# Reordering the start of an eight-core encoder layer: input tiles held behind weight slabs, and several items moved along a hand-written schedule

## The chip, the cores and the metric

The kernel runs on the eight cores of one Trainium2 chip, and every core runs the same program on its own part of the batch. The cores don't exchange data. The metric is the device time of the slowest core in microseconds (us), as the median of several executions. Cores 0 to 3 lie on one die, cores 4 to 7 on the other.

## What is computed

Each core handles one prompt sequence of 2048 rows and four short sample sequences of 16 rows each (64 rows), through one encoder layer with 1024 channels:

```
h   = rmsnorm(x)
z   = h @ w_in  -> q (8 heads x 64) | k (2 x 64) | v (2 x 64) | u (512 pooling channels)
a   = sliding-window attention (window 128, chunks of 64), with sinks and a relative bias
m   = trailing mean pooling of u (windows 2/4/8/16 on 4 channel groups) minus u, then w_pool, scale
x  += rmsnorm(concat(a, m) @ w_out)
x  += rmsnorm(SwiGLU(rmsnorm(x)))          # 2816 hidden channels
x  += sigmoid(x @ w_ple_gate) * (p @ w_ple)
```

For a sample, the pooling window also reaches back into 15 cached rows of u (`state_pool`, 4 x 15 x 512 on a core), and the attention into 128 cached rows of k and v. The newest rows of k, v and u are outputs as well.

## The kernel before

**Tiles, slots, steps.** Rows go in tiles of 128 (0 to 15 for the prompt, tile 16 for the 64 sample rows). Two tiles make a slot, whose normed and transposed rows lie in `hT`. The first half of the kernel is one loop of 41 steps (`for n in range(STEPS)`), written out on every engine: four steps for a slot (`i, cc = n // 4, n % 4`). Step n computes the scores of attention item n (64 queries; items 32 to 35 are the samples), and finishes items started two and three steps earlier (`LAG = 2`). In between, the same steps hold the projections of the next slot (`proj`, `v_rows`), the pooling map (`pool_map`), the rows of `w_out` (`w_out_rows`, `WO_AT`), and the norm of later tiles: `SQ1_AT` says at which step a tile's sum of squares is taken (ScalarE, `row_squares`, L893), `HB1_AT` at which its rows are scaled (GpSimd `rstd`, then ScalarE `norm_rows`, L902), and `TR1_AT` at which TensorE transposes them (`norm_transposes`, L444) and VectorE writes them to `hT` (`norm_cols`, L1186). Engines take their instructions in the written order, so the place of a line in the step is the schedule; semaphores hold an engine until its operands are there.

**Step n on VectorE** starts with the reciprocals of item n - 1, which need the exponentials of ScalarE (`exps`, L966), and `biased_max(n)` (L1270 to L1278), which needs the scores. ScalarE can do the exponentials of item n only after that, and GpSimd the product `normalise(n)` one step later.

**Before the loop.** GpSimd issues the four slabs of `w_in` (`ld_wA[0..3]`, 1.3 MB each as f32 in memory, bf16 in SBUF). SyncE issues the rows of tiles 0, 1, 2 and 3 at once, 0.5 MB each, waits for the last slab, and issues tiles 4 to 6, the pooling weights and the cached pooling rows `spx`. From tile 7 on, it waits for `d_wpl`, which VectorE sets in step 3. TensorE projects slot 0 by slabs: `first_slot(kp)` needs slab kp. Tiles 2 and 3 are normed and transposed between `first_slot(1)` and `first_slot(2)`; VectorE does the scaling of tiles 0 to 3 itself (`first_rows`, L1194). Between `first_slot(2)` and `first_slot(3)` stand two f32 products that turn a table read back from memory (`Hk`) into the attention bias (L786); VectorE copies them to `bias` and clears two columns before `scores(0)` (L538) may start. The `proj` calls (L459) of slot 1 start in step 1.

**Cached pooling rows.** In step 5 `sample_caches` transposes `spx` with 16 f32 products against an identity, each 15 rows deep and 15 columns wide (L597), then the cached keys `ckb` in 4 products (L604); ScalarE's copy of the latter stands ahead of `exps(5)`.

**PSUM banks** go round by `next(ring)`: whoever takes a bank waits for the reader of what it held.

**The end of the loop.** `v_rows(15)` and, at step 27, `v_rows(16)` (L500) give the V rows of the last tiles, `last_u_rows` follows at step 28. From step 30 on the first chunks of the feed-forward's gate and up products for tiles 0 to 2 (`gate_up(0, c)`, L653 and L660) are mixed into the steps; `GU_AT` lists them, `EARLY` is their number, and `half_tanh` and `times_both` finish them. The other chunks up to 21 follow the loop, then `down` (L676) with its weights in three parts, `wd_a`, `wd_b`, `wd_c` (`load_down`, L1521). After that the kernel is gate, up, down and the last products for five more groups of tiles.

## Time and profile before

| | |
|---|---|
| time before, median of 3 runs | 806.57 us (806.07 to 807.82) |
| profiled execution, its own time | 807.5 us |
| its slowest core's span (core 3) | 805.7 us |
| spans of the eight cores | 799.3 to 805.7 us |
| TensorE busy | 770.8 us (96%) |
| VectorE, ScalarE, GpSimd busy | 341.6 us (42%), 288.1 us (36%), 211.5 us (26%) |
| chain that ended last | TensorE 70% of the span, DMA 2%, VectorE 1%, ScalarE 1% |

In the rows, PE is TensorE's matmuls, PEld its weight loads, DVE VectorE, ACT ScalarE, POOL GpSimd and SP SyncE. A row of the timeline has the start, the time that the merged group took, engine, line, operation, tiles, and in brackets how long the engine had been idle and what it waited for. An f32 product is recorded as two instructions. Span and time of an execution differ by what lies around the span, here 1.8 us.

### The profile page before, as it was taken

What the parts mean: (1) busy time and instruction counts of PE and PEld (TensorE: products, weight loads), DVE (VectorE), ACT (ScalarE), POOL (GpSimd) and SP (SyncE); (2) the same over time, 40 slices, a digit from 0 to 9 for tenths busy, and PEclk for the clock granted to TensorE, in tenths of its full rate; (3) what the DMA queues carried; (4) which work ended last, traced back from release to release, by engine and by line L of the source; (5) the groups of instructions that cost most, each with busy time, mean ns of one, the idle gap of its engine ahead of it and who ended that gap; (6) DMA issues with size and microseconds to landing.
All of it is one profiled execution on the core that took longest, in us unless ns stands there. A gap on an engine that the chain in (4) does not pass through costs nothing.

```text
span 805.7 us, 12961 instructions; the slowest of 8 cores (799.3 to 805.7 us)
## 1 busy us (share of the span) xinstructions
PE 770.8 (96%) x5020; PEld 463.1 (57%) x5020; DVE 341.6 (42%) x751; ACT 288.1 (36%) x736; POOL 211.5 (26%) x280
## 2 busy tenths in 40 slices
PE   4779999999899999999999999999999999999997
PEld 3657677666455554555545555455554776566543
DVE  3473887687655431523224223332323243332125
ACT  2275787778442131323212222122321332222132
POOL 2274676566731023200320003200030211100010
PEclk9888999999999999999999999999999999999999
DMA  9985629418699898923440223202240144221001
GB/s 194 208 140 128 145 61 219 134 54 160 133 207 195 179 181 168 185 38 98 122 98 16 72 72 97 78 17 72 73 111 11 43 118 124 29 64 49 1 2 65
DMA packets 68221, 83.86 MB, mean 104 GB/s; under 512 B 36344, under 2 KB 50042, under 8 KB 68161
## 3 DMA queue, kind: packets, MB, share of 16 engines
q0 software_dynamic: 21808, 32.02, 24.3%
q1 hardware_dynamic: 45729, 50.28, 21.7%
q10 hardware_dynamic: 624, 0.75, 0.4%
q8 instruction: 40, 0.66, 0.3%
q14 instruction: 20, 0.16, 0.1%
HBM read 83.34 MB, written 17.66 MB: 125 GB/s over the span
## 4 chain that ended last, share of the span: by engine, by line
PE 70%; DMA 2%; DVE 1%; ACT 1%; issue 0%; SPq 0%; ACTq 0%; DVEq 0%
PE PS L676 20%; PE PS L653 17%; PE PS L660 16%; PE PS L751 7%; PE PS L637 3%; PE PS L620 3%; PE PS L741 2%; DMA y_p<-xn 1%; DMA pT<-pbf 0%; DMA x2T<-x2b 0%; PE PS L725 0%; DVE PS L1372 0%; DVE xn L1376 0%; SPq L1711 0%; ACT sig_x L1055 0%
## 5 line engine op out<-in xcount | busy, mean ns | idle before, releaser
L653 PE MATMUL PS<-hT,wg 128*128 128x384 bf16 (+1 forms) x880 | 156.4, 321 | 0.0
L660 PE MATMUL PS<-hT,wu 128*128 128x384 bf16 (+1 forms) x880 | 156.3, 321 | 0.0
L1326 DVE TENSOR_TENSOR actT<-PS,sg 128x384 bf16<-128x384 f32 (+2 forms) x116 | 60.2, 519 | 151.3 <-PE PS L660 127.6
L653 PEld LDWEIGHTS PS<-hT,wg 128*128 128x128 bf16 x880 | 85.4, 98 | 53.6 <-issue 0.4
L660 PEld LDWEIGHTS PS<-hT,wu 128*128 128x128 bf16 x880 | 86.1, 98 | 52.2
L988 ACT ACTIVATE sg<-PS 128x384 f32<-128x384 f32 (+2 forms) x116 | 53.2, 458 | 148.3 <-PE PS L653 105.5
L1508 POOL TENSOR_SCALAR stats<-stats 128x1 f32<-128x1 f32 (+1 forms) x50 | 12.8, 256 | 248.3 <-ACT x2b L998 101.9
L1552 POOL TENSOR_TENSOR Pn<-Sb,stats 128x768 bf16<-128x768 f32 (+3 forms) x36 | 47.3, 1314 | 78.0 <-DVE stats L1284 68.6
L459 PE MATMUL PS<-hT,wA 128*128 128x256 bf16 (+1 forms) x504 | 66.7, 288 | 0.0
L676 PE MATMUL PS<-wd_b,actT 128*128 128x512 bf16 (+1 forms) x272 | 64.3, 379 | 0.0
L676 PE MATMUL PS<-wd_c,actT 128*128 128x512 bf16 (+1 forms) x272 | 63.4, 379 | 0.0
L966 ACT ACTIVATE Sb<-Sb,stats 128x193 f32<-128x193 f32 (+3 forms) x132 | 57.7, 444 | 14.6 <-DVE stats L1270 11.5
L1335 DVE SCALAR_TENSOR_TENSOR PS<-PS,stats,gb 128x1024 f32<-128x1024 f32 x16 | 20.7, 1291 | 89.3 <-POOL stats L1511 89.3
L751 PE MATMUL PS<-wpg,x2T 128*128 128x512 bf16 x256 | 57.9, 379 | 0.3 <-DMA x2T<-x2b 0.3
L1579 POOL DMA_DIRECT2D pbf<-p_p x16 | 9.0, 565 | 185.0 <-DMA pT<-pbf 185.0
L459 PEld LDWEIGHTS PS<-hT,wA 128*128 128x128 bf16 x504 | 50.8, 102 | 9.1 <-issue 0.2
L998 ACT ACTIVATE x2b<-PS 128x1024 bf16<-128x1024 f32 x14 | 14.3, 1024 | 99.7 <-PE PS L676 89.5
L676 PE MATMUL PS<-wd_a,actT 128*128 128x512 bf16 (+1 forms) x204 | 49.6, 379 | 0.0
L1372 DVE SCALAR_TENSOR_TENSOR PS<-sig_x,PS 128x1024 f32<-128x1024 f32 x14 | 17.2, 1229 | 68.1 <-ACT sig_x L1055 68.1
L676 PEld LDWEIGHTS PS<-wd_b,actT 128*128 128x128 bf16 (+1 forms) x272 | 26.8, 99 | 31.9
L676 PEld LDWEIGHTS PS<-wd_c,actT 128*128 128x128 bf16 (+1 forms) x272 | 26.8, 99 | 31.9
L751 PEld LDWEIGHTS PS<-wpg,x2T 128*128 128x128 bf16 x256 | 24.8, 98 | 31.0 <-DMA x2T<-x2b 1.5
(183 smaller groups left out, 1063.7 us busy)
## 6 DMA issues: line engine op xcount, KB each, us to landing
xn<-sc_x SPq DMA_DIRECT2D x13, 512.0 KB, 3.6
xn<-sc_x POOLq DMA_DIRECT2D x11, 512.0 KB, 4.6
y_p<-xn SPq DMA_DIRECT2D x11, 512.0 KB, 2.6
xe<-x_p SPq DMA_DIRECT2D x8, 512.0 KB, 6.0
xn<-x_p SPq DMA_DIRECT2D x8, 512.0 KB, 7.8
wg<-w_gate POOLq DMA_DIRECT2D x4, 1024.0 KB, 13.5
wu<-w_up POOLq DMA_DIRECT2D x4, 1024.0 KB, 19.4
sc_x<-xe SPq DMA_DIRECT2D x8, 512.0 KB, 5.8
```

The lines of the kernel that those rows point to most:

```text
L459: m = pe.matmul(PF[bank][:, j * n:(j + 1) * n], wA[:, k, wc:wc + 128], hT[s % 2][:, k, 0:n], start=(k == 0), stop=(k == 7))
L620: m = pe.matmul(PF[bank][0:b_ - a, :], src[:, j % 4, a:b_], wo[:, j, hf * 512:(hf + 1) * 512], start=(j == 0), stop=(j == 7))
L637: m = pe.matmul(PF[bank][:, c0:c0 + 256], w[blk][:, k, cc:cc + 128], hT2[:, k, 0:256], start=(k == 0), stop=(k == 7))
L653: m = pe.matmul(PF[gbank][:, 0:n], wg[blk][:, k, cc:cc + 128], hT2[:, k, 0:n], start=(k == 0), stop=(k == 7))
L660: m = pe.matmul(PF[ubank][:, 0:n], wu[blk][:, k, cc:cc + 128], hT2[:, k, 0:n], start=(k == 0), stop=(k == 7))
L676: m = pe.matmul(PF[bank + hf][0:rows, :], actT[:, c, j * 128:j * 128 + rows], wd(c)[:, hf * 512:(hf + 1) * 512], start=(c == 0), stop=(c = ...
L751: m = pe.matmul(PF[4 + hf][0:rows, :], x2T[:, k, 0:rows], wpg[:, k, hf * 512:(hf + 1) * 512], start=(k == 0), stop=(k == 7))
L966: act.activation(out=Sb[a % 2][:, pi, 0:1 + nk], in_=Sb[a % 2][:, pi, 0:1 + nk], func=AF.Exp, bias=stats[:, c0 + pi:c0 + pi + 1], scale=1. ...
L988: act.activation(out=sg[:, 0:GN[g]], in_=PF[b][:, 0:GN[g]], func=AF.Silu).then_inc(a_sg, 1)
L1326: dve.tensor_tensor(out=actT[:, c, 0:n], in0=PF[P.bank(uk)][:, u0:u0 + n], in1=sg[:, 0:n], op=ALU.mult).then_inc(d_act, 1)
L1335: dve.scalar_tensor_tensor(out=pq[0:rows, :], in0=pq[0:rows, :], scalar=stats[0:rows, c + 4:c + 5], in1=gb[0:rows, :], op0=ALU.mult, op1=A ...
L1552: pool.tensor_tensor(out=Pn[a % 2][:, 0:np_, k0:k0 + nk], in0=Sb[a % 2][:, 0:np_, 1:1 + nk], in1=stats[:, c0 + 8:c0 + 8 + np_].unsqueeze(2 ...
```

## The change

At the start, SyncE waits for slab 2 before it issues tiles 2 and 3. The constant `j2` is issued by ScalarE's queue after `Hk` and `Hks`, and the cached keys by GpSimd's in step 1, ahead of `w_out`. TensorE does all four `first_slot` calls in a row and then the two bias products. The squares of tiles 2 and 3 stand behind the copies of slot 0's q and k, their scaling and their `norm_cols` in VectorE's step 0 around its copies of u, and their transposes in TensorE's step 0. VectorE scales tiles 0 and 1 before `norm_cols` of either. In steps 1 and 22 ScalarE scales a tile's rows ahead of the exponentials, and in step 5 the copy of the cached keys stands behind them.

The cached pooling rows come as 60 partitions and are transposed in 4 products of 60 rows by 60 columns. The squares of tile 15 move from step 20 to 21 and its scaling from 21 to 22. `v_rows(16)` moves from step 27 to 28, behind the pooling map and a transpose, and VectorE's copy of it from 28 to 29. The early chunks start at step 29 instead of 30, and there are 17 instead of 16.

```diff
@@ -195,7 +195,7 @@
     assert place["at"] <= tmp_at - 1024
     ckb = nc.alloc_sbuf_tensor_at("ckb", [128, 4, 128], BF16, offset=tmp_at - 1024)
     sel = nc.alloc_sbuf_tensor_at("sel", [128, 128], F32, offset=kT_at + 1536)
-    spx = nc.alloc_sbuf_tensor_at("spx", [128, 4, 512], F32, offset=tmp_at)
+    spx = nc.alloc_sbuf_tensor_at("spx", [128, 512], F32, offset=tmp_at)
     junk_mp = [nc.alloc_sbuf_tensor_at("junk_mp%d" % i, [128, 512], BF16, offset=tmp_at + 1024 * i) for i in range(2)]
     Hk = nc.alloc_sbuf_tensor_at("Hk", [128, 4, 256], F32, offset=wo_at)
     wplf = nc.alloc_sbuf_tensor_at("wplf", [128, 4, 128], F32, offset=xr1_at)
@@ -284,17 +284,17 @@
         SQ1_AT[max(n0 - 1, 0) if t % 2 == 0 else n0 + 2] = t
         HB1_AT[n0 + 1 + 2 * (t % 2)] = t
         TR1_AT[n0 + 2 + 2 * (t % 2)] = t
-    SQ1_AT.update({19: 14, 20: 15, 22: 16})
-    HB1_AT.update({20: 14, 21: 15, 23: 16})
+    SQ1_AT.update({19: 14, 21: 15, 22: 16})
+    HB1_AT.update({20: 14, 22: 15, 23: 16})
     TR1_AT.update({21: 14, 22: 15, 24: 16})
     SQ2_AT, HB2_AT, TR2_AT = {23: 0, 25: 1, 26: 2}, {24: 0, 26: 1, 27: 2}, {25: 0, 27: 1, 28: 2}
     WO_AT = {4 * (t // 2 + 1) + 2 + 2 * (t % 2): t for t in range(16)}
     WO_AT[35 + LAG + 1] = 16
     FP_BANK = {t: (0, 4)[j] if len(g) == 2 else (0, 2, 0)[j] if g[0] == 14 else (0, 2, 4)[j] for g in GROUPS for j, t in enumerate(g)}
 
-    GU_AT = {30: ((), (0,)), 31: ((1,), (2,)), 32: ((), (3,)), 33: ((4,), (5,)), 34: ((), (6,)), 35: ((7,), (8,)),
-             36: ((9,), ()), 37: ((10,), (11,)), 38: ((12,), (13,)), 39: ((14,), ()), 40: ((15,), ())}
-    EARLY = 16
+    GU_AT = {29: ((), (0,)), 30: ((), (1,)), 31: ((2,), (3,)), 32: ((), (4,)), 33: ((5,), (6,)), 34: ((), (7,)), 35: ((8,), (9,)),
+             36: ((10,), ()), 37: ((11,), (12,)), 38: ((13,), (14,)), 39: ((15,), ()), 40: ((16,), ())}
+    EARLY = 17
 
 
     ZG = [((4, 0), (1, 2), (3,), (5, 6), (7, 8)) if s < 7 else tuple((oc,) for oc in (4, 0, 1, 2, 3, 5, 6, 7, 8)) for s in range(8)]
@@ -344,7 +344,7 @@
 
     P = PsumCounts()
 
-    ring = itertools.chain((3, 4, 5, 6, 7) * 5, itertools.cycle((3, 4, 5)))
+    ring = itertools.chain((3, 4, 5, 6, 7) * 5, (3, 4), itertools.cycle((3, 4, 5)))
     rows_ring = itertools.cycle((6, 7))
 
     N_qk = numbered((s, oc, p) for s in range(8) for oc in ((4, 0, 1, 3) if s < 7 else (4, 0, 1, 2, 3)) for p in range(2 if s == 7 else 1))
@@ -592,9 +592,8 @@
                 for s, v in P.take(("spx",), bank, (d_us, 1)):
                     pe.wait_ge(s, v)
                 pe.wait_ge(ld_spx, 16)
-                for b in range(4):
-                    for gi in range(4):
-                        m = pe.matmul(PF[bank][:, b * 64 + gi * 16:b * 64 + gi * 16 + 15], spx[0:15, b, gi * 128:(gi + 1) * 128], identf[0:15, 0:15], start=True, stop=True)
+                for gi in range(4):
+                    m = pe.matmul(PF[bank][:, gi * 60:gi * 60 + 60], spx[0:60, gi * 128:(gi + 1) * 128], identf[0:60, 0:60], start=True, stop=True)
                 m.then_inc(full[bank], 1)
                 bank = next(ring)
                 for s, v in P.take(("ck",), bank, (a_ck, 1)):
@@ -773,18 +772,14 @@
             pe.wait_ge(ld_sink, 48)
             pe.matmul(PF[bank][:, 0:5], sel[0:10, :], snk[0:10, 0:5], start=True, stop=True).then_inc(full[bank], 1)
             take_first_slot()
-            first_slot(0)
-            first_slot(1)
-            norm_transposes("n1", 2, 0)
-            norm_transposes("n1", 3, 1)
-            first_slot(2)
+            for kp in range(4):
+                first_slot(kp)
             pe.wait_ge(ld_j2, 16); pe.wait_ge(ld_hk, 32)
             for pi in (0, 2):
                 bank = pi // 2
                 for s, v in P.take(("bias", pi), bank, (d_bias, pi // 2 + 1)):
                     pe.wait_ge(s, v)
                 pe.matmul(PF[bank][:, 0:384], j2[:, 0, :], Hk[:, pi:pi + 2, 0:192], start=True, stop=True).then_inc(full[bank], 1)
-            first_slot(3)
             for n in range(STEPS):
                 i, cc = n // 4, n % 4
                 if n < NITEM:
@@ -795,6 +790,8 @@
                         pe.wait_ge(sm, v)
                     pe.wait_ge(ld_hks, 16)
                     pe.matmul(PF[bank][:, 0:144], j2[:, 1, :], Hks[:], start=True, stop=True).then_inc(full[bank], 1)
+                    norm_transposes("n1", 2, next(ring))
+                    norm_transposes("n1", 3, next(ring))
                 if 0 <= n - LAG - 1 < NITEM:
                     p_times_v(n - LAG - 1)
                 if i < 7:
@@ -826,9 +823,8 @@
                         v_rows(2 * i + 2 + cc // 2)
                 for c in GU_AT.get(n, ((), ()))[1]:
                     gate_up(0, c)
-                if n == 27:
+                if n == 28:
                     v_rows(16)
-                if n == 28:
                     last_u_rows()
                 if n in WO_AT and WO_AT[n] == 16:
                     w_out_rows(16)
@@ -1062,7 +1058,6 @@
             act.dma_start(out=snk[0:2, 0:4], in_=sinks_t[:, :]).then_inc(ld_sink, 16)
             act.dma_start(out=snk[2:10, 4:5], in_=bass.AP(tensor=sinks.tensor, offset=0, ap=[[1, 8], [1, 1]])).then_inc(ld_sink, 16)
             act.dma_start(out=sel[0:10, :], in_=c_sel[:, :]).then_inc(ld_sink, 16)
-            act.dma_start(out=j2[:], in_=c_j2.rearrange("p (k q) -> p k q", k=2)).then_inc(ld_j2, 16)
             for t in range(2):
                 row_squares("n1", t)
             act.wait_ge(d_rsb, 1)
@@ -1072,10 +1067,11 @@
             for hh in range(2):
                 act.dma_start(out=Hk[hh * 64:(hh + 1) * 64, :, :].rearrange("q j t -> q (j t)")[:, 0:960], in_=bass.AP(tensor=rb_dram.tensor, offset=hh * 1024, ap=[[1, 64], [1, 960]])).then_inc(ld_hk, 16)
             act.dma_start(out=Hks[:], in_=bass.AP(tensor=rb_dram.tensor, offset=48, ap=[[256, 8], [1, 16], [1, 144]])).then_inc(ld_hks, 16)
+            act.dma_start(out=j2[:], in_=c_j2.rearrange("p (k q) -> p k q", k=2)).then_inc(ld_j2, 16)
+            for z in z_of(0, 4, 1, 3):
+                qk_copy(0, z)
             for t in range(2, 4):
                 row_squares("n1", t)
-            for z in z_of(0, 4, 1, 3):
-                qk_copy(0, z)
             for n in range(STEPS):
                 i, cc = n // 4, n % 4
                 if 0 <= n - LAG - 1 < NITEM:
@@ -1085,11 +1081,13 @@
                         qk_copy(i + 1, z)
                 for c in GU_AT.get(n, ((), ()))[0]:
                     half_tanh(c)
+                if n in (1, 22):
+                    norm_rows("n1", HB1_AT[n])
+                if n < NITEM:
+                    exps(n)
                 if n == 5:
                     full_of(("ck",))
                     act.activation(out=ksT[:, :, 0:128], in_=PSB[P.bank(("ck",))][:, 0:512].rearrange("p (b t) -> p b t", b=4), func=AF.Copy).then_inc(a_ck, 1)
-                if n < NITEM:
-                    exps(n)
                 if 1 <= i < 9 and cc == 0:
                     pool_copy(i - 1)
                 if n == 0:
@@ -1098,7 +1096,7 @@
                 if i < 7 and cc == 1:
                     for z in z_of(i + 1, 1, 2):
                         qk_copy(i + 1, z)
-                if n in HB1_AT:
+                if n not in (1, 22) and n in HB1_AT:
                     norm_rows("n1", HB1_AT[n])
                 if n in HB2_AT:
                     norm_rows("n2", HB2_AT[n])
@@ -1106,7 +1104,7 @@
                     mix_squares(WO_AT[n])
                 if i < 7 and cc in (1, 3):
                     v_copy(2 * i + 2 + cc // 2)
-                if n == 27:
+                if n == 28:
                     v_copy(16)
                 if n in SQ1_AT:
                     row_squares("n1", SQ1_AT[n])
@@ -1383,8 +1381,8 @@
             full_of(("gcol", 0))
             dve.tensor_copy(out=gcol[0][:], in_=PF[P.bank(("gcol", 0))][:, 0:8]).then_inc(d_gcol, 1)
             first_rows(0)
+            first_rows(1)
             norm_cols("n1", 0)
-            first_rows(1)
             norm_cols("n1", 1)
             full_of(("gcol", 2))
             dve.tensor_copy(out=gcol[2][:], in_=PF[P.bank(("gcol", 2))][:, 0:8]).then_inc(d_gcol, 1)
@@ -1393,10 +1391,6 @@
             dve.tensor_copy(out=bias_s[:, 0:1], in_=PF[P.bank(("sinks",))][:, 4:5]).then_inc(d_snk, 1)
             for z in (V, Pn[0], Pn[1]):
                 dve.memset(z[:], 0.0).then_inc(d_clear, 1)
-            for t in (2, 3):
-                first_rows(t)
-            for t in (2, 3):
-                norm_cols("n1", t)
             for pi in (0, 2):
                 full_of(("bias", pi))
                 dve.tensor_copy(out=bias[:, pi:pi + 2, 1:193], in_=PF[P.bank(("bias", pi))][:, 0:384].rearrange("p (a t) -> p a t", a=2)).then_inc(d_bias, 1)
@@ -1410,12 +1404,16 @@
                     reciprocals(n - 1)
                 if n < NITEM:
                     biased_max(n)
-                if n == 28:
+                if n == 29:
                     state_vk(1)
                 if n == 0:
+                    for t in (2, 3):
+                        first_rows(t)
                     dve.wait_ge(g_init, 1)
                     for z in z_of(0, 5, 7):
                         u_copy(0, z)
+                    for t in (2, 3):
+                        norm_cols("n1", t)
                 for c in GU_AT.get(n, ((), ()))[0]:
                     times_both(c)
                 if cc == 0 and n in TR1_AT:
@@ -1442,7 +1440,7 @@
                 if n == 5:
                     full_of(("spx",))
                     dve.tensor_copy(out=uTs[:].rearrange("p (g b) t -> p g b t", g=4)[:, :, :, 1:16],
-                                    in_=PF[P.bank(("spx",))][:, 0:256].rearrange("p (b g t) -> p g b t", b=4, g=4)[:, :, :, 0:15]).then_inc(d_us, 1)
+                                    in_=PF[P.bank(("spx",))][:, 0:240].rearrange("p (g b t) -> p g b t", b=4, g=4)).then_inc(d_us, 1)
                 if n == 27:
                     state_vk(0)
                 if n == 29:
@@ -1586,20 +1584,20 @@
             pool.wait_ge(g_half, 1)
             for t in range(4):
                 rstd("n1", t)
-            pool.dma_start(out=ckb[:], in_=ck.rearrange("b k c -> k b c")).then_inc(ld_ck, 16)
             for n in range(STEPS):
                 i, cc = n // 4, n % 4
-                if (cc == 1 and n > 1 or n == 3) and n in HB1_AT:
+                if (cc == 1 or n in (3, 22)) and n in HB1_AT:
                     rstd("n1", HB1_AT[n])
                 if 0 <= n - 1 < NITEM:
                     normalise(n - 1)
-                if not (cc == 1 and n > 1 or n == 3) and n in HB1_AT:
+                if not (cc == 1 or n in (3, 22)) and n in HB1_AT:
                     rstd("n1", HB1_AT[n])
                 if n - 1 in WO_AT:
                     rstd("mp", WO_AT[n - 1])
                 if n in HB2_AT:
                     rstd("n2", HB2_AT[n])
                 if n == 1:
+                    pool.dma_start(out=ckb[:], in_=ck.rearrange("b k c -> k b c")).then_inc(ld_ck, 16)
                     pool.dma_start(out=wo[:], in_=w_out.rearrange("(k p) c -> p k c", p=128)).then_inc(ld_wo, 16)
                 if n == 20:
                     pool.dma_start(out=Vsc[:], in_=cv.rearrange("b k c -> k b c")).then_inc(ld_vsc, 16)
@@ -1723,6 +1721,7 @@
             sp.dma_start(out=identf[:], in_=c_ident[:, :]).then_inc(ld_identf, 16)
             xn_load(1)
             sp.dma_start(out=invc[:], in_=c_invc[:, :]).then_inc(ld_invc, 16)
+            sp.wait_ge(ld_wA[2], 16)
             xn_load(2)
             xn_load(3)
             sp.wait_ge(ld_wA[3], 16)
@@ -1731,7 +1730,7 @@
             xn_load(6)
             sp.dma_start(out=wplf[:], in_=w_pool.rearrange("g d e -> d g e")).then_inc(ld_wpl, 16)
             sp.dma_start(out=psb[:], in_=bass.AP(tensor=pool_scale.tensor, offset=0, ap=[[0, 128], [128, 4], [1, 128]])).then_inc(ld_wpl, 16)
-            sp.dma_start(out=spx[0:15, :, :], in_=spool.rearrange("b t c -> t b c")).then_inc(ld_spx, 16)
+            sp.dma_start(out=spx[0:60, :], in_=spool.rearrange("b t c -> (b t) c")).then_inc(ld_spx, 16)
             sp.dma_start(out=gb[:], in_=bass.AP(tensor=g_mix_post.tensor, offset=0, ap=[[0, 128], [1, 1024]])).then_inc(ld_gb[0], 16)
             sp.wait_ge(d_wpl, 1)
             for t in range(7, 27):
```

## Rows read from the trace of the kernel before

**Rows 1.** The span of core 0.

```profile
core 0: 803.8 us, clock 0.991
```

**Rows 2.** Three stretches of core 3: engines, clock, DMA share.

```profile
core 3: us, PE busy (x) PEld busy (x) DVE busy (x) ACT busy (x) POOL busy (x), PEclk, DMA share, GB/s
...
50.00:60.00 10.00, 7.22 (x69) 5.50 (x67) 8.77 (x37) 7.59 (x24) 6.26 (x5) 0.84 1.04 166
60.00:70.00 10.00, 10.00 (x68) 8.81 (x67) 1.77 (x4) 2.95 (x11) 4.11 (x6) 0.67 0.59 189
...
64.50:71.00 6.50, 6.50 (x35) 5.47 (x35) 1.25 (x4) 2.35 (x9) 0.66 (x1) 0.50 0.20 76
```

**Rows 3.** One short stretch of core 3 in which only input tiles move.

```profile
34.00:35.00 1.00, 1.00 (x11) 0.90 (x10) 0.63 (x3) 0.39 (x2) 0.00 (x0) 1.00 1.02 418
```

**Rows 4.** The slabs `wA` by tile, core 3, before 60 us.

```profile
DMA to landing us min/median/max: 13.5/21.6/27.2
```

**Rows 5.** The tiles `xe` (0 to 7) by tile, core 3, before 60 us.

```profile
DMA to landing us min/median/max: 3.6/6.0/17.3
```

**Rows 6.** TensorE timeline, core 3: slab 2, scores(0), projection of slot 1.

```profile
27.57 4.02 PE L481 MATMUL PS<-hT,wA 128*128 128x256 bf16 x18 [3.02 <-DMA wA<-w_in]
...
36.26 0.24 PE L538 MATMUL PS<-kT,qT 64*128 64x64 bf16 x4
...
37.49 3.67 PE L459 MATMUL PS<-hT,wA 128*128 128x256 bf16 x32
```

**Rows 7.** Timeline of TensorE on core 0: bias, slab 3, scores(0).

```profile
29.02 1.51 PE L786 MATMUL PS<-Hk,j 128*128 128x384 f32 x4
31.76 2.14 PE L481 MATMUL PS<-hT,wA 128*128 128x256 bf16 x18 [1.23 <-DMA wA<-w_in]
...
34.05 0.24 PE L538 MATMUL PS<-kT,qT 64*128 64x64 bf16 x4
```

**Rows 8.** VectorE timeline, core 3: tiles 2 and 3, steps 0 and 2.

```profile
23.11 0.75 DVE L1194 TENSOR_SCALAR hb<-xe,stats 128x1024 bf16<-128x1024 f32 x1 [0.75 <-POOL stats L1511]
23.78 2.35 DVE L1186 TENSOR_TENSOR hT<-PS,gcol 128x1024 bf16<-128x1024 bf16 x2
...
37.61 1.28 DVE L1224 COPY uT<-PS 128x512 f32<-128x512 f32 x2
...
44.09 0.18 DVE L1284 RECIPROCAL stats<-stats 128x4 f32<-128x4 f32 x1 [1.51 <-ACT Sb L966]
```

**Rows 9.** Timeline of TensorE, steps 5 to 7 of core 3.

```profile
62.05 5.08 PE L597 MATMUL PS<-identf,spx 15*128 15x15 f32 x32
...
67.46 3.62 PE L459 MATMUL PS<-hT,wA 128*128 128x256 bf16 x16
...
78.42 1.91 PE L459 MATMUL PS<-hT,wA 128*128 128x256 bf16 x16
```

**Rows 10.** Timeline of ScalarE, step 20 of core 3.

```profile
159.08 1.07 ACT L893 ACTIVATE hb<-xn 128x1024 bf16<-128x1024 f32 x1
```

**Rows 11.** Timeline of TensorE, step 21 of core 3.

```profile
160.57 0.40 PE L556 MATMUL PS<-ident,Pn 128*128 128x128 bf16 x4 [1.72 <-ACT aT L972]
```

**Rows 12.** Timeline of TensorE, steps 27 and 28 of core 3.

```profile
202.51 1.08 PE L500 MATMUL PS<-wA,hT 128*64 128x128 bf16 x16 [1.70 <-DVE uTs L1227]
...
206.04 1.77 PE L620 MATMUL PS<-wo,plT 128*128 128x512 bf16 x4
```

**Rows 13.** Timeline of TensorE, steps 29 and 30, first and last wait.

```profile
214.11 0.40 PE L556 MATMUL PS<-ident,Pn 128*128 128x128 bf16 x4 [0.48 <-ACT aT L972]
...
217.46 1.02 PE L620 MATMUL PS<-wo,aT 128*128 128x512 bf16 x4 [0.20 <-DVE xr L1215]
```

**Rows 14.** Line L1521 of core 3, the weights of the down product.

```profile
L1521 POOL DMA_DIRECT2D wd_c<-w_down x1: 954/954/954, 290.1 to 290.1; - x1
...
DMA to landing us min/median/max: 16.8/24.7/25.8
```

**Rows 15.** Timeline of TensorE, first use of `wd_c`.

```profile
321.05 10.52 PE L676 MATMUL PS<-wd_c,actT 128*128 128x512 bf16 x48
```

## The prediction, made before the changed kernel was run

> **What bounds the kernel now.** I read the cores first, then stretches of 10 us from end to end, then TensorE's waits, and last the timelines where it waits. All eight cores follow one pattern; the slowest is core 3 with 805.7 us, core 0 has 803.8 [rows 1]. The stretches say where time can be had at all. From about 58 us on TensorE is busy without a break, and a microsecond saved in front of that point, or of TensorE's own work behind it, comes off the end. Up to 60 us it isn't: between 50 and 60 us TensorE works 7.2 of 10 us and VectorE 8.8, and between 60 and 70 TensorE is full, but at a granted clock of 0.67 [rows 2]. Behind 60 us only three places with a wait of weight are left: 1.72 us at 160 [rows 11], 1.70 us at 201 [rows 12] and four waits of together 1.7 us between 213 and 218, the first and the last of them in [rows 13]. So there are four places to price: the start, step 5, steps 20 to 22, and steps 27 to 30.
>
> **The start: slabs.** The last slab lands at 3.7 + 27.2 = 30.9 us on core 3 [rows 4], slab 2 at 27.6 [rows 6]. Tiles 2 and 3 (1.05 MB) are now out of the way of slabs 0 to 2. Bounds: nothing, if they only used gaps; 5.3 us, if the slabs gain a whole slab's gap for them. Tiles alone move at 418 GB/s [rows 3], which makes 2.5 us; this is the nearest row, and some small transfers go too, so I take 3 us: slab 2 at 24.5, slab 3 at 28 to 28.5. Tiles 2 and 3 are issued at 24.5 and have begun to move when slab 3 is nearly in; I let them land by 31.
>
> **The start: order on TensorE.** Before, the bias products (1.51 us) stand in front of the last slab's products and are hidden by the wait for it; from the start of those to scores(0) are 34.05 - 31.76 = 2.3 us [rows 7]. Now they stand behind: 2.1 us of slab products, 1.5 of bias, and about 1.2 for VectorE's second bias copy and the clears, 4.8 us. So scores(0) comes at 28.5 + 4.8 = 33.3 us on core 0 (34.05 before, -0.7), and on core 3, where slab 2's products ran 4 us at half clock [rows 6], at about 34.2 (36.26 before, -2.1). The reorder pays back most of what the slabs gain.
>
> **The start: tiles 2 and 3 in step 0.** Their work lay in the wait for slab 2. Now VectorE does, between biased_max(0) and the end of step 0, two scalings of 0.75 us, the copies of u (1.28) and two norm_cols (2.35) [rows 8]. The first projection of slot 1, which started 1.2 us after scores(0) [rows 6], needs the last of these: 1.4 + 1.5 + 1.3 + 2.35 = 6.4 to 6.6 us after it. Behind it the order on ScalarE bites: the copy of that projection (1.9 us of products [rows 9]) stands ahead of the scaling of tile 4 and of the exponentials of item 1, which end at about +11.7. VectorE's reciprocals of item 1, at 44.09 [rows 8] or +7.8 before, come at +11.8, 4.0 us later; VectorE had small waits in step 2 that give back 0.8. From there to step 5 VectorE is the bound [rows 2], so the rest stays: **+3.2 us**. With scores(0): **+2.5 us on core 0, +1.1 on core 3**. The cached keys' transfer now stands in GpSimd's step 1 in front of w_out and costs its queue 1.2 us; normalise(1) behind it is read only in step 3, so this is hidden, and w_out lands before step 6 wants it.
>
> **Step 5.** The 16 products take 5.08 us, and TensorE is the bound here. Recorded as 32 halves, they run at 0.16 us each; four products make 8 halves, 1.1 us with a tail. That is 4.0 us off. The granted clock is at 0.5, the 1.2 GHz level, from the midst of these narrow products until 71 us, with no idle time in front [rows 2]: the 16 products of L459 behind them take 3.62 us where the same group takes 1.91 later [rows 9]. With a short burst in their place I expect the full clock: 1.7 us more. Bounds of this edit: -2.8 us (cores whose 16 products ran mostly at full clock, and the clock falls all the same) and -5.7. ScalarE's copy of the keys no longer holds exps(5), and o_copy(3) is then just in time. I take **-5.4**.
> The Trainium skill says in TensorE: Matmul & The Clock Gate, LDWEIGHTS (loading the stationary operand), that the load's time goes by its columns and not by how many rows deep it is. The trace has only loads of 15 rows for this line; by the rule the 60 rows cost nothing, and the sum stays the same.
>
> **Tile 15.** At 160.57 TensorE waits for o_copy(18), which stands behind tile 15's squares (1.07 us [rows 10]): 1.07 of the 1.72 go. In step 21 the squares take the place that the scaling leaves. But the scaling now follows the squares at once, through GpSimd's pair, and the transposes in step 22 wait for it about 1.35 us. Sum **+0.3**, between -1.1 (if the transposes don't wait) and +1.4.
>
> **V rows.** v_rows(16) takes the bank of a u projection and waits 1.70 us for VectorE's copy [rows 12]. One step later it takes a bank of the pooling map, which ScalarE has read by then; scores(28), P times V and w_out's rows, all ready, fill the place. **-1.7**. On core 3 (and core 5) the clock fell behind this wait: four products of w_out take 1.77 us against 1.02 at full clock [rows 12, 13], two groups of them 1.7 us together. There it is **-3.4**.
>
> **Chunks.** Steps 29 and 30 hold little for TensorE, and VectorE is behind; a chunk of 2.6 us in step 29 fills the four waits, and the chunk moved forward is work that TensorE would do anyway. **-1.7** (between -0.5 and -2.2). VectorE pays 1.1 us for it in step 29 and is then not late for p_times_v(28). Cover that could go: wd_c is issued at 290.1, lands 25.8 us later [rows 14], at 315.9, and is used at 321.05 [rows 15]. As a chunk now lies before its issue instead of behind it, that slack of 5.1 shrinks by 2.6 and still holds.
>
> **Sum.** Core 3: 1.1 - 5.4 + 0.3 - 3.4 - 1.7 = -9.1, 796.6 us. Core 0: 2.5 - 5.4 + 0.3 - 1.7 - 1.7 = -6.0, 797.8. The slowest of eight decides, and a fall of the clock like core 3's, 1.7 us, will hit one or two of them somewhere; half of that, 0.8, makes a span of 798.6, 7.1 us under 805.7. The profiled execution took 1.8 us beside its span and 807.5 in all, 0.9 over the median of the runs. So 806.57 - 7.1 = **799.5 us**.
>
> **Rivals.**
> - *The start gains.* If slab 3 comes at 27 or earlier and the exponentials of item 1 don't wait, the start gives -2 instead of +2.5: 795.0. For it: the slabs' upper bound; against: VectorE's extra 3.9 us of tiles 2 and 3.
> - *Slab 3 shares.* Tiles 2 and 3, issued as slab 2 lands, take half of what slab 3 still needs; it lands at 31 as before, scores(0) at 35.8: 2.5 us more, 802.0. For it: tiles 2 and 3 took up to 17.3 us to land beside the slabs [rows 5], so queues do share. The Trainium skill says so too (DMA: Bandwidth & Descriptors, Queues, rings and completion order): a DMA engine goes round the queues that have work. By that rule 802.0 is the time.
> - *The second half gives nothing.* v_rows's wait and those of steps 29 and 30 come back elsewhere, as VectorE's chain through step 28 to 30 is the bound: +3.4, 802.9.
> - *Slower.* The tiles land late, in the 17.3 us that they took before [rows 5]: 24.5 + 17.3 = 41.8. From landing to the first projection are about 5.4 us (squares 1.07, scaling 0.75, norm_cols 2.35, and 1.2 for the pair and the transposes, an estimate), so it starts at 47 instead of 40: +7.2, and TensorE, idle that long, does its first products (3.67 us [rows 6]) at half clock, as it did slab 2's after its wait: +3.3. That is 810.0. With the clock's part it is slower than before from a landing at about 38 on. Against it: only one slab is left beside them, not three. Without the clock's part the same makes 806.7, no change.
>
> **How the numbers follow.** Forecast 0.50, own range 797.5 to 801.5; the start gains 0.12; slab 3 shares 0.15; the second half gives nothing 0.11; no change 0.05; slower 0.07. The range from 795.5 to 803.5 leaves out the last two and half of the first rival, 0.18. 0.2% is 1.6 us, about what a measurement of this kernel can tell from no change. Faster: 0.50 + 0.12 + 0.15 + 0.11 = 0.88, same 0.05, slower 0.07.
>
> **What would show it.** Slab 3's products at 28.5 and scores(0) at 33.3 to 34.2; TensorE idle for some 3 us in front of L459 at 40, waiting for L1186; the four products of L597 in 1.1 us and L459 behind them at 1.9 us; the wait at step 21 down to 0.65 with one of 1.35 before tile 15's transposes; no wait at L500; no waits in steps 29 and 30. Wrong it would be if VectorE's chain from step 0 to 5 has slack that I didn't see, or if the clock falls at other places than now.

## The result, and the profile after

The changed kernel is slower: 813.64 us against 806.57 of the kernel before, the ratio is 1.0074 with a 95% interval of 1.0054 to 1.0094. The forecast was 799.5 us, with a range of 795.5 to 803.5. So the question is not only where 7 us were lost, but where 14 went.

The profiled execution took 814.25 us. Its cores, with span and granted clock; the order of the cores has changed, core 0 is now the slowest and core 3 the fastest [rows 1]:

```profile
core 0: 812.4 us, clock 0.981
...
core 3: 800.6 us, clock 0.994
```

The start on core 0, from TensorE's timeline (start, duration, line and operands, number, and in brackets the idle time in front and what ended it); these answer to [rows 7]:

```profile
29.25 4.02 PE L481 MATMUL PS<-hT,wA 128*128 128x256 bf16 x18 [3.94 <-DMA wA<-w_in]
...
33.49 1.94 PE L782 MATMUL PS<-Hk,j 128*128 128x384 f32 x4
36.44 0.24 PE L538 MATMUL PS<-kT,qT 64*128 64x64 bf16 x4 [1.01 <-DVE PS L1399]
...
42.79 6.19 PE L459 MATMUL PS<-hT,wA 128*128 128x256 bf16 x32 [1.93 <-DVE hT L1184]
```

Slab 3 landed 2.5 us earlier on this core (29.2 us against 31.7), as forecast. But slab 2 also came earlier, so that TensorE now waits 3.94 us for slab 3 and not 1.23; behind that wait its 18 products take 4.02 us where they took 2.14. The projection of slot 1 takes 6.19 us where it took 3.67. scores(0) is 2.4 us later than before on this core.

Step 5 on core 0 ([rows 9] has core 3 of before), and below it the 16 products in front of step 5's on core 0 of before:

```profile
63.60 3.62 PE L459 MATMUL PS<-hT,wA 128*128 128x256 bf16 x16
...
68.00 1.32 PE L596 MATMUL PS<-identf,spx 60*128 60x60 f32 x8
...
69.82 1.92 PE L459 MATMUL PS<-hT,wA 128*128 128x256 bf16 x16 [0.17 <-DVE uTs L1442]
```

```profile
56.54 3.23 PE L459 MATMUL PS<-hT,wA 128*128 128x256 bf16 x16
```

The four products take 1.32 us (1.1 was forecast) and what follows them runs at the full clock, as forecast. But the 16 products in front of them take 3.62 us. A slow stretch lay there before too (3.23 us, and 2.89 on core 3, where the full clock gives 1.91), so it has grown: in the changed kernel these products take 3.5 to 3.6 us on seven of the eight cores.

Tile 15 on core 3, which answers to [rows 11], and steps 29 and 30 on core 0, which answer to [rows 13]:

```profile
153.36 0.40 PE L556 MATMUL PS<-ident,Pn 128*128 128x128 bf16 x4 [0.69 <-ACT aT L968]
...
160.43 0.61 PE L444 MATMUL PS<-ident,hb 128*128 128x128 bf16 x8 [1.47 <-ACT hb L898]
```

```profile
211.92 0.40 PE L556 MATMUL PS<-ident,Pn 128*128 128x128 bf16 x4 [0.47 <-ACT aT L968]
...
216.44 0.40 PE L556 MATMUL PS<-ident,Pn 128*128 128x128 bf16 x4 [0.48 <-ACT aT L968]
```

Now what the prediction doesn't speak of. Two places far behind the change hold long waits, in code that the diff doesn't touch. The first gate product of group 1, and two products of the fourth group (`ple_rows`), core 0:

```profile
331.67 2.72 PE L652 MATMUL PS<-hT,wg 128*128 128x384 bf16 x8 [3.26 <-DVE xn L1337]
334.19 1.73 PE L659 MATMUL PS<-hT,wu 128*128 128x384 bf16 x8
335.76 1.46 PE L652 MATMUL PS<-hT,wg 128*128 128x384 bf16 x8
...
658.66 0.81 PE L740 MATMUL PS<-wpe,pT 128*128 128x512 bf16 x3 [1.96 <-DMA pT<-pbf]
676.23 1.49 PE L740 MATMUL PS<-wpe,pT 128*128 128x512 bf16 x3 [2.74 <-DMA pT<-pbf]
```

The first of them was there before on this core, but shorter, with the clock left at its upper level:

```profile
329.77 1.46 PE L653 MATMUL PS<-hT,wg 128*128 128x384 bf16 x8 [1.94 <-DVE xn L1339]
```

To see what each stretch of the program costs I took marks from TensorE's timelines: the start of scores(5) and scores(6) (S5, S6), the first down product of each group (D0 to D5), the end. This table has the mean over the eight cores of each profiled execution, us; the stretch from D1 to D3, not shown, takes 197.2 us in every kernel, and what follows D5 takes 49.8. One execution scatters: sv_pad24 and sv_pad24_xs are the same program up to D0 and differ there by 1.5 us. Each ratio is taken against executions of the kernel before from the same batch, whose median lay between 805.6 and 806.9 us, so kernels of different batches are better compared by it. In some executions the cores of one die had a lower granted clock and the time was much longer; the ratios leave these out and the medians don't, which without them would be 810.14 for start_only, 802.73 for after_pad24_xs, 796.98 for svc_pad24_xs, and for the others at most 0.4 us lower.

| kernel | S5 | S6 | D0 | D0 to D1 | D3 to D4 | time, median | ratio to before, 95% |
|---|---|---|---|---|---|---|---|
| before | 54.5 | 69.3 | 299.5 | 98.9 | 80.9 | 806.57 | |
| after | 58.6 | 69.1 | 296.8 | 101.5 | 85.2 | 813.64 | 1.0054 to 1.0094 |
| start_only | 57.9 | 72.4 | 302.9 | 99.1 | 80.9 | 810.88 | 1.0040 to 1.0064 |
| start_order | 60.8 | 75.5 | 305.6 | 98.9 | 80.8 | 812.84 | 1.0074 to 1.0100 |
| step5_only | 53.9 | 62.7 | 292.6 | 101.0 | 84.9 | 806.15 | 0.9991 to 1.0009 |
| late_only | 54.1 | 68.7 | 296.3 | 102.6 | 80.9 | 807.69 | 1.0008 to 1.0029 |
| after_pad24 | 59.2 | 69.1 | 296.8 | 100.7 | 81.0 | 807.91 | 1.0008 to 1.0031 |
| sv_pad24 | 54.2 | 63.5 | 294.5 | 99.0 | 80.8 | 801.94 | 0.9937 to 0.9962 |
| sv_pad24_xs | 53.9 | 62.7 | 293.0 | 98.6 | 81.0 | 802.20 | 0.9939 to 0.9965 |
| svc_pad24_xs | 54.2 | 62.7 | 290.1 | 98.6 | 80.8 | 797.43 | 0.9875 to 0.9904 |
| svc_xs_pad0 | 54.4 | 63.6 | 290.7 | 99.3 | 86.5 | 802.39 | 0.9934 to 0.9964 |
| svc_xs_pad12 | 54.3 | 63.0 | 290.3 | 99.4 | 81.5 | 800.06 | 0.9905 to 0.9932 |
| svc_xs_pad48 | 53.9 | 62.4 | 290.2 | 99.4 | 81.1 | 799.42 | 0.9898 to 0.9924 |
| after_pad24_xs | 58.0 | 67.5 | 295.2 | 99.3 | 81.0 | 803.28 | 0.9936 to 0.9970 |
| after_warm_xs | 57.3 | 66.8 | 294.5 | 98.8 | 80.9 | 800.48 | 0.9902 to 0.9938 |
| sc_pad24_xs | 54.0 | 63.0 | 292.8 | 98.6 | 81.0 | 799.76 | 0.9900 to 0.9931 |
| before_xs | 54.2 | 68.5 | 299.0 | 98.6 | 81.0 | 805.68 | 0.9975 to 1.0000 |

The first two lines say where it went in the mean: up to D0 2.7 us are won; 2.6 are lost in group 1 and 4.3 in the fourth group, and 0.6 come back from D4 to D5. That is 3.6 us in the mean span (802.4 to 806.0), but the slowest core's rose by 6.7: its distance to the mean grew from 3.3 to 6.4 us.

For core 0, whose span was forecast at 797.8 and is 812.4, the missing 14.6 us can be laid out in full. D0 comes 0.6 us later where 6.0 earlier was forecast, which makes 6.6; group 1 adds 2.8, the fourth group 5.8, and 0.5 come back behind it. On core 3 D0 came 10.0 us earlier (9.1 forecast), and only the fourth group's 5.7 us stand against it.

### The profile page after: what moved, and what is told of

It is laid out like the page before. It is cut to its first block, busy times and chain, and to the rows that moved or that the text cites. A ratio compares the mean times of both kernels' runs of the same rounds, so it can differ in the third digit from the quotient of the medians.

```text
span 812.4 us, 12867 instructions; the slowest of 8 cores (800.6 to 812.4 us)
## 1 busy us (share of the span) xinstructions
PE 766.7 (94%) x4948; PEld 460.4 (57%) x4996; DVE 339.9 (42%) x752; ACT 288.7 (36%) x736; POOL 211.7 (26%) x280
## 4 chain that ended last, share of the span: by engine, by line
PE 80%; DMA 8%; ACT 4%; DVE 4%; issue 2%; POOL 2%; SPq 0%; DVEq 0%; POOLq 0%; ACTq 0%
PE PS L652 17%; PE PS L675 16%; PE PS L659 16%; PE PS L619 7%; PE PS L750 7%; PE PS L459 5%; DMA wA<-w_in 3%; DMA xn<-sc_x 2%; PE PS L636 2%; PE PS L740 2%; DMA y_p<-xn 1%; PE PS L581 1%; PE PS L556 1%; DMA pT<-pbf 1%; ACT hb L898 1%
## 5 line engine op out<-in xcount | busy, mean ns | idle before, releaser
L459 PE MATMUL PS<-hT,wA 128*128 128x256 bf16 (+1 forms) x504 | 66.8, 288 | 2.1 <-DVE hT L1184 1.9
L675 PE MATMUL PS<-wd_c,actT 128*128 128x512 bf16 (+1 forms) x271 | 63.4, 379 | 0.1
```

The source lines that it names most:

```text
L459: m = pe.matmul(PF[bank][:, j * n:(j + 1) * n], wA[:, k, wc:wc + 128], hT[s % 2][:, k, 0:n], start=(k == 0), stop=(k == 7))
L675: m = pe.matmul(PF[bank + hf][0:rows, :], actT[:, c, j * 128:j * 128 + rows], wd(c)[:, hf * 512:(hf + 1) * 512], start=(c == 0), stop=(c = ...
```

## The experiments

### One part of the change at a time

Four kernels, all built on the kernel before or after. start_only has the diff's hunks for the start; step5_only those of `spx` and of the order on ScalarE in step 5; late_only those of tile 15, V rows and chunks. after_pad24 is the changed kernel with this in front of the transposes of tile 0:

```
             pe.wait_ge(d_ident, 1)
+            for _ in range(24):
+                pe.matmul(PF[0][0:16, 0:16], ident[:, 0:16], ident[:, 0:16], start=True, stop=True)
             norm_transposes("n1", 0, next(ring))
```

The reason for the last: the trace has 40 packets of 16 KB on a queue of their own, q8. I take them for TensorE's instructions, fetched in equal pieces of its stream; that they move when instructions are added or taken away is what the runs below show. The 12 products that step 5 no longer has were recorded as 24 halves with a weight load each, so the stream is 48 instructions shorter from there on, and all later packets would fall elsewhere in the program.

> Only the start is changed: the wait for slab 2 in front of tiles 2 and 3, the order on TensorE, ScalarE, VectorE and GpSimd up to step 1; step 5, tile 15, V rows and chunks are as before. Theory 1 (the start costs time, and the waits of ple_rows in the fourth group come from the number of TensorE instructions, which is unchanged here): scores(5) comes 4 us later than before, the first down projection 4 us later, the waits of ple_rows stay under 0.5 us: 810.5 us. Theory 2 (those waits come from the moment at which the fourth group runs, whatever shifts it): they appear here too, with 3 us or more: 814 us.

> Only the cached pooling rows in four products instead of 16, which takes 24 of TensorE's recorded matmuls and 24 weight loads out of its stream. Theory 1: scores(6) comes 5 us earlier, one or two of these are lost at the first gate_up of group 1, and the fourth group's ple_rows wait 1 to 3 us twice, because 48 instructions fewer shift the packets of the instruction queue onto the stores of y: 805 to 807 us, about no change. Theory 2: the waits hang on absolute time or on the moved chunk; with only 4 us of shift they stay under 0.5 us: 802 to 803 us.

> Only tile 15, V rows and chunks; TensorE's stream has as many instructions as before. Theory 1: the steps from 20 on gain 2 us and the first down projection comes 2 us earlier, no waits of ple_rows over 0.5 us; the first gate_up of group 1 waits 1 us longer: 805 to 806 us. Theory 2 (the moved chunk or the time is what makes the waits): they appear with 3 us: 808 us.

> The changed kernel with 24 small products of 16 columns (24 matmuls and 24 weight loads) added where TensorE is idle, at 8 us, so that its stream has again as many instructions behind step 5 as before; their results are not used. Theory 1: the packets of the instruction queue go back to their old places, the waits of ple_rows in the fourth group fall under 0.5 us, and 4 us are won: 809 to 810 us. Theory 2: the added products change nothing: 813.6 us.

Measured: 810.88, 806.15, 807.69 and 807.91 us. The waits of the fourth group are there in the two kernels whose stream is short (after 85.2 us from D3 to D4, step5_only 84.9) and in none of the others (80.8 to 81.0), and 24 unused products at 6.4 us, where TensorE idles, take them away. It isn't the hour: after reaches D3 at 595.6 us and before at 595.7, both in the mean, and only after has them; step5_only and sv_pad24 (below) reach it 4.8 and 4.9 us earlier than before, and only step5_only has them. It isn't the moved chunk either, which late_only has. Theory 1 holds. after_pad24 wins 5.7 us in the time, more than the 4 expected; 4.1 of it lie from D3 to D4.

How it comes about is seen in the transfers. Here is a store of `y_p` and what went over the queues of core 3 meanwhile, first before, in 3 us, then after, in 5 us (DMA queue, packets, megabytes, share of 16 engines; then the issue with its KB and us to landing):

```profile
q1 hardware_dynamic: 143, 0.52, 43.4%
...
y_p<-xn SPq DMA_DIRECT2D x1, 512.0 KB, 2.6
```

```profile
q1 hardware_dynamic: 144, 0.52, 26.5%
q8 instruction: 1, 0.02, 1.1%
...
y_p<-xn SPq DMA_DIRECT2D x1, 512.0 KB, 4.5
```

The store is issued 48.9 us behind D3 in both. Counted from D3, the instruction packets come at 30.9, 47.0 and 63.0 us before, and at 34.4, 50.3 and 66.9 after: before, none starts while one of the two stores of this stretch moves; now one starts 1.5 us behind the store's issue, in the middle of it, and the next does the same to the store at 66.0. With the padding on core 0 of after_pad24 they are at 31.0, 46.8 and 63.4 and the store takes 2.7 us:

```profile
L1720 SPq DMA_DIRECT2D y_p<-xn x1: 337/337/337, 638.0 to 638.0; - x1
...
DMA to landing us min/median/max: 2.7/2.7/2.7
```

This packet took 0.9 us on one of the 16 engines. The store lands later, SyncE issues the load of xs only then (4.5 us behind the store's issue and not 2.7, core 3), the transposes of `pT` are queued behind it, and TensorE waits for `pT`.

The link holds over all profiles. Of the stores of `y_p` on all cores of the 17 kernels, 107 have a packet that starts 0.2 to 1.7 us behind their issue: they land after 3.3 to 5.2 us, 4.2 in the median. 1572 have none from 0.8 us before to 3.3 us behind: they land after 2.6 to 3.0. A hit costs only where TensorE comes to wait: in svc_pad24_xs (below) the store 79 us behind D3 is hit on seven cores and takes 4.1 to 4.5 us, and D3 to D4 stays at 80.8. The Trainium skill has a rule that bears on it, in DMA: Bandwidth & Descriptors, Queues, rings and completion order: a DMA engine takes a whole packet of one queue before it turns to the next queue. The trace agrees that queues share an engine; that it is the hit engine's share of the store that comes late, and why the store loses 1.9 us to a packet of 0.9, is not shown.

start_only came as its first theory had it. late_only was some 2 us slower than expected: it wins 3.2 us up to D0 and loses 3.7 in group 1.

### Group 1, and which pair is worth keeping

Why does TensorE wait in group 1 once it gets there early? The trace gives a chain on SyncE and GpSimd: load of tile 4's x1, its scaling, load of tile 5's, its scaling, the transposes of tile 5, and only then, in program order, VectorE's `ffn_norm(0)`, whose result frees the bank that the first gate product wants. The transfers of the chain are slow, because from 290 to 315 us the DMA engines are full (share 0.97 to 1.14 in stretches of 5 us on core 0 of before): `wd_c` [rows 14], tiles, transposes, and two loads of xs that are wanted 25 us later. The test moves those two:

```
             x1_load(4)
-            xs_load(0)
-            xs_load(1)
             norm_transposes(3)
             x1_load(5)
+            xs_load(0)
+            xs_load(1)
```

sv_pad24 is the kernel before with step5_only's hunks, those for v_rows(16) with state_vk(1), and the padding; sv_pad24_xs has the moved loads too; svc_pad24_xs has the new chunk table besides. start_order is start_only without SyncE's wait for slab 2.

> Before with two parts of the change only, the four products of step 5 and v_rows(16) one step later, and the 24 small products at 8 us that keep the length of TensorE's stream. Theory 1: 6.9 us won by step 5 and 1.5 by v_rows up to the first down projection, no waits of ple_rows as there were in step5_only (4 us), and 2 to 3 us lost in group 1, where TensorE waits for the chain of transfers behind the first down projection: 800.5 us. Theory 2 (something else than the stream's length gave after_pad24 its time): the waits of ple_rows are back: 804.5 us.

> The same, with SyncE's loads of xs for tiles 0 and 1 (1 MB) moved behind x1_load(5). Theory 3: what TensorE waits for in group 1 is the chain x1_load(4), scaling, x1_load(5), scaling, transposes of tile 5, and its loads are slow (9 to 12 us each) because the DMA engines are full and xs 0 and 1, which are wanted only 25 us later, run beside them: x1_load(4) lands in 6 to 8 us, TensorE's wait at group 1's first gate_up goes away on all cores, D0 to D1 98.6: 798 us. Rival (the loads are slow because of the weights wd_c and not of xs, or because all cores are in this stretch at once): the wait stays at 2 us in the mean: 800.5 us.

> The same with the chunks from step 29 too. Theory 3: with the chain of transfers shortened, the chunk's 1 to 2 us are kept: 796.5 us. Rival (the last up chunk of group 0, behind which the transposes of hT start, now comes 2.6 us earlier in relation to wd_c, and this alone makes them slow): TensorE waits 2 us or more at group 1's first gate_up, 800 us.

> start_only without SyncE's wait for slab 2: tiles 2 and 3 go beside the slabs as before, but the orders on TensorE, ScalarE, VectorE and GpSimd are the new ones. If the order costs the time (tiles 2 and 3's scaling and norm_cols behind scores(0), the first projection of slot 1 on a TensorE that has idled): scores(2) comes 6 us later than before as in start_only, 811 us. If the transfers' wait does: scores(2) comes at most 2 us later, 807.5 us.

Measured: 801.94, 802.20, 797.43 and 812.84 us. Tile 5's x1 on core 0, without and with the move, issue and landing:

```profile
L1687 SPq DMA_DIRECT2D xn<-sc_x x1: 346/346/346, 302.2 to 302.2; - x1
...
DMA to landing us min/median/max: 8.1/8.1/8.1
```

```profile
L1687 SPq DMA_DIRECT2D xn<-sc_x x1: 341/341/341, 299.3 to 299.3; - x1
...
DMA to landing us min/median/max: 5.1/5.1/5.1
```

With the move TensorE waits nowhere from D0 to D1 on any core, in sv_pad24_xs and in svc_pad24_xs, and the stretch takes 98.6 us on all eight. So the mechanism is shown, but with V rows and step 5 alone there was little to win (99.0 to 98.6, and no difference in the time, where 798 us had been expected). With the chunk in, the pair that differs by the move alone is after_pad24 and after_pad24_xs (next section): the waits of up to 4.0 us on six cores go, but for one of 0.14. svc_pad24_xs with the loads in their old places was not run. Its 797.43 us are the best of this study, 1.1% under before.

Why the loss in group 1 was smaller in sv_pad24 (below 0.1 us over before's) than in step5_only (2.0) I can't say; they reach D0 at 294.5 and 292.6 us. One term is known for the kernels with the new chunk table: in the mean `wd_c` is issued 10.4 us ahead of D0 there and not 12.9, as a chunk lies now in front of its issue, and the transposes behind D0 share the engines with it for longer.

start_order tells the two halves of the start apart. The new order alone makes scores(2) 8.9 us later in the mean (48.8 against 39.9); the wait for slab 2 gives 2.7 of them back. So it isn't the held-back tiles that cost, it is what the order does with them.

### How long a stream, and the price of the start

The same kernel svc_pad24_xs with 0, 12 and 48 padding products, and the changed kernel with padding and moved loads:

> svc_pad24_xs without the 24 small products, so that TensorE's stream is 48 instructions shorter than before. Theory 1: relative to the down projection of group 3 the packets of the instruction queue come at +34, +50 and +67 us and not at +31, +47 and +63; the stores of y issued at +49 and +65 take 4.5 us and not 2.6, D3 to D4 is 84.5 and not 80.8: 801.3 us. Theory 2: the length of the stream is nothing: 797.4 us.

> svc_pad24_xs with 12 small products, a stream 24 instructions shorter than before. Theory 1: the packets of the instruction queue come at about +32.6, +48.5 and +65, right in front of the transposes of x2T (+31.8) and of the stores of y (+48.9, +64.1) or in them: some of these land 1 us later, D3 to D4 between 81 and 84: 798.5 us. Theory 2: 797.4 us.

> svc_pad24_xs with 48 small products, a stream 48 instructions longer than before, the same distance to the other side. Theory 1: the packets come at about +28, +44 and +60, away from the stores of y and from x2T: D3 to D4 80.8, 797.4 us; a loss in another group, if the packets fall on its stores there, would show as a down projection that comes later. Rival (any deviation from the old length costs, through the code's alignment): 801 us.

> The changed kernel with both corrections: 24 small products, and xs for tiles 0 and 1 loaded behind x1_load(5). The waits at group 1's first gate_up go away on all cores, D0 to D1 98.6: 804.5 us, 3.4 us under after_pad24. What is then left between it and svc_pad24_xs (797.4) is the price of the new start and of tile 15: 6 to 7 us. Rival (the start costs nothing once the transfers are right): 798 us.

Measured: 802.39, 800.06, 799.42 and 803.28 us. D3 to D4 follows the distance of packet and store. On core 3, counted from D3, the packet near the store of 48.9 comes at 49.6 with no padding, 48.6 with 12, 42.8 with 48; the store lands after 4.4, 3.1 and 2.6 us; D3 to D4 is 87.0, 81.8 and 81.0. It isn't the old length that is good: a stream 48 longer is as good in this group as the old one.

It then loses 1.1 us from D4 to D5 in the mean (76.9 against 75.8), and that sits on three cores: there the store 119 us behind D3 takes 4.7 or 4.8 us and D4 to D5 77.5 to 79.6, on the other five 3.2 or 3.3 us and at most 76.2. A packet starts 2.6 to 2.8 us behind that store's issue on all eight, so what sets the three apart stays open. With 12 D4 to D5 is 76.7, though no store of `y_p` in it takes over 2.7 us; that too stays open.

The other 0.8 us lie in group 1, on cores 4 to 7, nearly all without a wait of TensorE. They are not the padding's: all four kernels of this batch have them, with 0, 12, 24 and 48 products, and their granted clock is 0.96 or 0.97 from 300 to 340 us, against 1.00 in svc_pad24_xs of the batch before. So by the ratios, 0.9875 to 0.9904 for 24 products against 0.9898 to 0.9924 for 48 and 0.9905 to 0.9932 for 12, it is not shown that 24 is better than 48.

after_pad24_xs is 5.1 us behind svc_pad24_xs at D0 (295.2 against 290.1), 4.8 of it already at S6: these 4.8 are the price of the new start in a program whose transfers are right, and tile 15 is left with about 0.3.

### The clock in the start, V rows, and the loads of xs by themselves

after_warm_xs is after_pad24_xs with the 24 padding products moved and widened:

```
             for kp in range(4):
+                if kp == 3:
+                    for _ in range(16):
+                        pe.matmul(PF[0][:, 0:512], ident[:], wA[:, 0, 0:512], start=True, stop=True)
                 first_slot(kp)
...
+                if (s, z) == (1, ZG[1][0]):
+                    for _ in range(8):
+                        pe.matmul(PF[bank][:, 0:512], ident[:], wA[:, 0, 0:512], start=True, stop=True)
                 pe.wait_ge(d_hT["n1"], 17 if s == 7 else 2 * s + 2)
```

> after_pad24_xs with the 24 added products not at 8 us and small but 512 columns wide and where TensorE idles in the new start: 16 in the wait for slab 3, 8 in front of the first projection of slot 1; the results are not used and the stream is as long as before. Theory 4 (2 to 3 us of the new start's price is the clock, which falls behind waits of 3 to 4 us that the old start did not have): slab 3's products take 2.1 us on all cores, the first projection of slot 1 4 us and not 6, scores(2) comes 3 us earlier, the step-5 products find the full clock: 800.5 us against 803.3. Rival (VectorE's chain through steps 0 to 2 alone sets the price): scores(5) at 58 as before, 803.3 us.

> svc_pad24_xs with v_rows(16) and state_vk(1) back in their old steps, so only step 5 and the chunks of the change. If the moved V rows win what was forecast (1.7 us): 799 us against 797.4. If they win nothing of their own, as step 27 to 31 took 28.2 us in step5_only and 29.1 in sv_pad24: 796.5 to 797.4 us.

> Before with SyncE's loads of xs 0 and 1 moved behind x1_load(5) and nothing else. Theory 3 (the chain of transfers in group 1 costs only where TensorE is early): only the cores that waited in before (core 0, 2 us) gain, the slowest core is another: 806 us, no change. Rival (the move wins time of its own): 803 us or less.

Measured: 800.48, 799.76 and 805.68 us. In after_warm_xs, core 0:

```profile
29.29 2.14 PE L484 MATMUL PS<-hT,wA 128*128 128x256 bf16 x18 [0.59 <-DMA wA<-w_in]
...
34.01 0.24 PE L541 MATMUL PS<-kT,qT 64*128 64x64 bf16 x4 [1.01 <-DVE PS L1405]
...
40.27 3.67 PE L462 MATMUL PS<-hT,wA 128*128 128x256 bf16 x32 [0.71 <-DVE hT L1190]
```

Slab 3's products are at 2.14 us again and the projection at 3.67: TensorE was kept busy, and the granted clock stayed at the upper level. On the eight cores they took 2.1 us and 3.7 to 4.0. The two times that these 18 products of 256 columns took, 2.14 and 4.02 us, are 119 and 223 ns each. The Trainium skill, in TensorE: Matmul & The Clock Gate, Wait — 56ns, not 53.3ns?, gives the start-to-start time as the columns over 1.2 GHz when cold, and as the columns over 2.4 GHz plus a small floor when warm. The trace agrees within 15 ns.

The time is some 2.5 us less, about as theory 4 had it, but scores(2) comes only 1.0 us earlier in the mean and not 3, and S6 0.7. The reason is the unused products themselves. In the mean slab 3's products shrink from 2.87 to 2.13 us and the projection from 5.54 to 3.74, but the former start 1.3 us behind the landing of slab 3, as the 16 products last too long, and the projection 0.55 us later behind scores(0). Core 7 has the most of it, where slab 3 had landed at 27.6 us:

```profile
27.77 3.62 PE L781 MATMUL PS<-wA,ident 128*128 128x512 bf16 x16
31.23 2.13 PE L484 MATMUL PS<-hT,wA 128*128 128x256 bf16 x18
```

So my estimate of the clock's price up to scores(2), from these two terms, is 2.5 us; the new start made scores(2) 6.2 us later (46.1 against 39.9 in before), and the rest goes with the new order of the work. S6 is still 4.1 us behind svc_pad24_xs.

For V rows my expectation "they win nothing of their own" failed. Step 27 to step 31 takes, in the mean, 28.2 to 29.0 us in the five kernels that have neither edit there (28.6 over all), 29.1 and 28.6 with the V rows moved (sv_pad24 and sv_pad24_xs), 30.0 with only the chunk (sc_pad24_xs, 2.6 of it the chunk), and 28.0 with both. That makes +0.2 us for the V rows alone, -1.2 for the chunk alone and -3.2 for both. The edits pay as a pair. Step 30 of sv_pad24 and step 27 of sc_pad24_xs, core 0:

```profile
207.72 1.87 PE L619 MATMUL PS<-wo,aT 128*128 128x512 bf16 x4 [1.23 <-DVE xr L1215]
```

```profile
194.99 1.08 PE L500 MATMUL PS<-wA,hT 128*64 128x128 bf16 x16 [1.71 <-DVE uTs L1228]
```

With V rows alone the wait of 1.70 us goes, and on this core VectorE is late instead in step 30, where the clock halves too (1.87 us against 1.02); the chunk is what covers that wait. On the cores where this doesn't happen the stretch takes 27.6 us.

before_xs gains nothing that this measurement can tell: its interval ends at 1.0000. The wait of core 0 in group 1 is gone, as expected.

## Why the prediction was wrong, point by point

- **Slabs**: right. Slab 2 landed at 23.1 us and slab 3 at 28.1 in the mean (forecast 24.5 and 28 to 28.5), tiles 2 and 3 by 33 and not 31. None of the rivals on transfers came true. But the one called slower, with a chance of 0.07, had the price of the clock in it: 3.3 us for the first projection at half clock. Without any late tile it was paid, with 2.1 us in the mean (5.8 us and not 3.67).
- **Order on TensorE**: the terms were right and the clock was left out. The gain of slab 2 lengthens the wait for slab 3, and behind 3.94 us of idleness its products ran at half clock on core 0. There scores(0) came 2.4 us later, where 0.7 earlier was forecast; in the mean over the cores these products took 2.97 us and scores(0) came 0.3 earlier.
- **Tiles 2 and 3 in step 0**: the projection of slot 1 came 6.4 us behind scores(0), as forecast. It was then taken to run in 3.67 us as before; it took 6.19, and 5.0 to 6.4 on the eight cores. VectorE's reciprocals of item 1 came 13.2 us behind scores(0) on core 0, where 11.8 was forecast. For scores(5) +1.1 to +2.5 was forecast for start and order together; +3.4 was measured in start_only and +4.1 in the changed kernel, where it ranged from +0.7 on core 3 to +7.0 on core 0. This step was mis-sized by 1 to 3 us in the mean. [rows 6] had the sign in it: slab 2's products at half clock behind a wait of 3.02 us.
- **Step 5**: -5.4 forecast, -6.0 by itself (S5 to S6 14.8 to 8.8), and -4.3 behind the new start, in the mean over the cores, as there the products in front of it run at or near half clock on seven cores (in step5_only on four).
- **Tile 15**: waits of 0.65 and 1.35 forecast, 0.69 and 1.47 measured, +0.4 and not +0.3 on core 3.
- **V rows and chunks**: -3.4 forecast on core 0, -2.8 measured (S27 to S31 28.20 to 28.04, less the chunk's 2.6); -5.1 forecast on core 3, -4.4 measured (29.88 to 28.05). The sum was 0.6 to 0.7 us too high, the split into two independent terms wrong.
- **Sum up to the first down product**: -6.0 to -9.1 forecast, -2.7 measured in the mean. On core 3 it was -10.0, on core 0 +0.6.
- **Slowest core**: 0.8 us was put down for falls of the clock on one or two cores. The distance of the slowest core to the mean grew by 3.1.
- **Behind it**: the step that failed most is not a term of the sum but a sentence in front of it, that a microsecond saved before 58 us or of TensorE's own work behind it "comes off the end". It didn't, twice. In group 1 TensorE had little over the chain of transfers, and none on core 0, where it waited 1.94 us before already (D0 to D1 100.7 us), a further wait of weight behind 60 us, which the prediction left out as it had read the waits of core 3. It cost 2.6 us in the mean; what the prediction said of `wd_c`, that its slack of 5.1 shrinks by 2.6 and still holds, was right for `wd_c` and silent on the transfers that it runs beside. And in the fourth group 12 products fewer cost 4.3 us through the places of the instruction packets. The edit of step 5 was priced at -5.4 and was worth nothing by itself in the end (step5_only: 0.9991 to 1.0009).

With these two put right, start and tile 15 left out and the rest kept, the kernel takes 797.43 us, and most of what was forecast for step 5, V rows and chunks is there. That this is near the 799.5 of the forecast is chance: it is another kernel, without the start.
